# The central block's bidirectional scan: started from zero during the slot stage, the incoming states added afterwards

**Profiler page.** How to read it: one execution, slowest core, us unless ns; L and a number is a source line. 1 busy time by engine, 2 the same in 40 slices (tenths; PEclk the granted TensorE clock), 3 DMA queues, 4 the chain that set the end, 5 groups by cost and what they waited for, 6 DMA issues and landing times.

```text
span 692.6 us, 8454 instructions; the slowest of 8 cores (680.1 to 692.6 us)
## 1 busy us (share of the span) xinstructions
PE 590.1 (85%) x3110; PEld 508.4 (73%) x3110; DVE 521.5 (75%) x879; ACT 315.2 (46%) x522; POOL 371.3 (54%) x230
## 2 busy tenths in 40 slices
PE   4679987979489859888993989999999999999960
PEld 2258876957379849787572749999988989898850
DVE  1535984478485749974789777888888888888877
ACT  2234363029448777649831354333333334343330
POOL 0036685800686427975463266666666666656543
PEclk7559998789879979998997999999999999999996
DMA  8997874003024024141572255243434334344401
GB/s 243 328 300 238 250 237 184 0 1 122 2 93 150 4 93 154 61 147 61 159 274 74 98 175 183 93 151 122 152 121 147 128 131 140 124 136 138 149 35 61
DMA packets 23481, 94.52 MB, mean 136 GB/s; under 512 B 2704, under 2 KB 2832, under 8 KB 21136
## 3 DMA queue, kind: packets, MB, share of 16 engines
q1 hardware_dynamic: 22432, 90.31, 38.6%
q10 hardware_dynamic: 1008, 3.67, 1.6%
HBM read 92.92 MB, written 1.05 MB: 136 GB/s over the span
## 4 chain that ended last, share of the span: by engine, by line
DVE 37%; PE 31%; issue 12%; DMA 8%; POOL 6%; ACT 4%; SPq 1%; DVEq 0%; ACTq 0%; POOLq 0%
DVE work L1408 21%; PE ps L519 17%; DVE work L1390 6%; DMA work<-x_win 5%; PE ps L687 3%; POOL work L1470 3%; PE ps L635 3%; PE ps L650 3%; DMA work<-w_mix 2%; POOL work L1483 2%; DVE work L1129 2%; DVE work L1151 2%; ACT work L988 2%; PE ps L560 1%; PE ps L568 1%
## 5 line engine op out<-in xcount | busy, mean ns | idle before, releaser
L1450 POOL TENSOR_TENSOR ring<-work,ring 128x1024 fp32r<-128x1024 f32 x82 | 203.6, 2494 | 184.4 <-ACT ring L762 184.4
L519 PE MATMUL ps<-x,ring 128*128 128x384 f32 (+1 forms) x1344 | 248.0, 343 | 0.2 <-POOL ring L1450 0.2
L519 PEld LDWEIGHTS ps<-x,ring 128*128 128x128 f32 x1344 | 239.7, 191 | 9.7 <-POOL ring L1450 4.8
L1408 DVE SCALAR_TENSOR_TENSOR work<-ps,work 128x252 f32<-128x252 f32 (+1 forms) x352 | 167.1, 480 | 31.8 <-ACT work L988 21.6
L519 PE MATMUL ps<-x,keep 128*128 128x260 f32 (+2 forms) x864 | 116.3, 296 | 12.7 <-DVE work L1129 11.6
L519 PEld LDWEIGHTS ps<-x,keep 128*128 128x128 f32 x864 | 113.6, 194 | 14.4 <-DVE work L1129 11.8
L762 ACT ACTIVATE ring<-work 128x1024 fp32r<-128x1024 f32 x82 | 84.0, 1049 | 16.3 <-DMA work<-w_mix 16.3
L730 PE MATMUL ps<-ring,x 128*128 128x512 f32 x264 | 65.5, 397 | 8.7 <-POOL ring L1450 7.9
L1129 DVE SCALAR_TENSOR_TENSOR work<-ps,pars,work 128x256 f32<-128x256 f32 (+2 forms) x108 | 45.1, 481 | 31.9 <-ACT work L795 31.8
L730 PEld LDWEIGHTS ps<-ring,x 128*128 128x128 f32 x264 | 48.1, 188 | 23.4 <-issue 13.2
L635 PE MATMUL ps<-work 128*128 128x256 f32 (+2 forms) x176 | 53.2, 467 | 13.9 <-DVE work L1129 8.9
(11 more groups left out here) (148 smaller groups left out, 585.2 us busy)
## 6 DMA issues: line engine op xcount, KB each, us to landing
work<-w_up SPq DMA_DIRECT2D x44, 512.0 KB, 4.4
work<-w_ada SPq DMA_DIRECT2D x32, 512.0 KB, 6.9
work<-w_mix SPq DMA_DIRECT2D x24, 512.0 KB, 7.5
work<-w_down SPq DMA_DIRECT2D x22, 512.0 KB, 3.9
work<-x_slot SPq DMA_DIRECT2D x8, 1040.0 KB, 5.4
work<-w_ada SPq DMA_DIRECT2D x8, 1024.0 KB, 19.4
work<-gate ACTq DMA_DIRECT2D x7, 512.0 KB, 3.6
work<-rows SPq DMA_DIRECT2D x2, 1024.0 KB, 5.4
```

Source lines behind the costliest of these rows:

```text
L519: mm = pe.matmul(dst, w[:, a, k * P:(k + 1) * P], x[:, b, k, lo:lo + n], start=k == 0 and i == 0, stop=k == KT - 1 and i == 2)
L1408: v.scalar_tensor_tensor(out=part, in0=z_of(p, s)[:, dr:dr + OWN // GRID_W, at:at + w], scalar=tap_w[:, p, s, k:k + 1], in1=part, op0=ALU. ...
L1450: g.tensor_tensor(hi[:, 1], land[LAND_OF[i]], hi[:, 0].bitcast(F32), ALU.subtract).then_inc(w_lo, 1)
```

**Old kernel.**

| what | value |
|---|---|
| median of 3 runs | 692.65 us (691.75 to 692.67) |
| the profiled execution's own time | 694.48 us |
| span in that profile, slowest core (core 4) | 692.6 us (all cores 680.1 to 692.6) |
| TensorE matmul busy | 590.1 us (85%) |
| VectorE busy | 521.5 us (75%) |
| GpSimd busy | 371.3 us (54%) |
| ScalarE busy | 315.2 us (46%) |

**Reference program.**

```python
def _linear_scan(a, u, h0, reverse):
    """h_t = a_t * h_{t-1} + u_t along axis 1 (reverse: from the last position), start state h0 (B, C)."""
...
def _mixer(...):
...
    hc_f = _rglru(xr_c, *dir_f, None, False)
    hc_b = _rglru(xr_c, *dir_b, None, True)
    hl_f = _rglru(xr_l, *dir_f, hc_f[:, -1], False)
    hl_b = _rglru(xr_l, *dir_b, hc_b[:, 0], True)
    y_rg_l = (hl_f + hl_b).astype(h_lat.dtype) * jax.nn.gelu(rg_l)
    y_cv_l = _conv_group(cv_l, cg_l, conv_w, conv_b, conv_ln_g, conv_ln_b)
    out_lat = jnp.concatenate([y_cv_l, y_rg_l], axis=-1) @ w_out
```

**Modification.**

`zero_start` runs the window's scans from an initial state of zero, in place in `un_u`, at the end of loop passes SLOT0 + 2 (forward) and SLOT0 + 3 (backward). `decay_products` scans the decays alone, from 1, with a zero addend, in place in `un_a`, at the end of passes SLOT0 + 4 and SLOT0 + 5. At the end of the last pass (NB - 1) the two zero-start results are added and multiplied by the GELU gate, and both arrays of products are multiplied by it, in four operations of 128 x 1536. Once `from_at` is complete, each group needs two operations: product array times the forward state plus the sum, then the same with the backward state. All of this is on VectorE; GpSimd's two sums and two products of groups 0 and 1 are gone.

```diff
@@ -190,6 +190,7 @@
         from_part = sb("from_part", [P, GT])
         from_at = sb("from_at", [P, 2, GT])
         eps = sb("eps", [P, 1])
+        zero = sb("zero", [P, 1])
         mean_of_group = sb("mean_of_group", [P, P])
         stats = sb("stats", [P, 2, 2, 6])
         moments = sb("moments", [P, 5, 2])
...
@@ -482,7 +483,7 @@
             s.dma_start(x_tile, x_tok.rearrange("a p d -> p a d")).then_inc(tok_in, 16)
             for n in range(ADA_COLS + KT, ADA_COLS + KT + 4):
                 ada(n)
-            s.wait_ge(win_scan, 2 * GT)
+            s.wait_ge(win_mix, GT)
             s.dma_start(ln_rows, rows1[:, 2:4, :]).then_inc(ln1_in, 16)
             s.dma_start(tap_w, taps.rearrange("p (n s t) -> p n s t", s=2, t=TAP_N)).then_inc(taps_in, 16)
             s.wait_ge(g1_ready, 1)
...
@@ -947,7 +948,7 @@
             for i in range(2, GT):
                 high(AT[(W_OUT2, i)])
             for g in range(GT):
-                a.wait_ge(*((win_mix_p, 2 * (g + 1)) if g < 2 else (win_mix, 2 * (g - 1))))
+                a.wait_ge(win_mix, g + 1)
                 for x, hi in zip(pieces(h_win[0][:, g:g + 1]), y_pieces(y16[:, 0, GT + g:GT + g + 1, :])):
                     a.activation(hi, x, ACT.Copy).then_inc(rg_hi, 1)
 
...
@@ -1181,6 +1182,35 @@
                     for d, part in ((0, from_f[:, NS:NS + 1]), (1, from_b[:, 1:2])):
                         step(v.scalar_tensor_tensor(out=from_at[:, d, :], in0=end_of(u), scalar=part,
                                                     in1=from_at[:, d, :], op0=ALU.mult, op1=ALU.add))
+
+            def zero_start(d):
+
+                order = slice(None, None, -1) if d else slice(None)
+                for g in range(GT):
+                    h = un_u[d][:, g, :][:, order]
+                    v.tensor_tensor_scan(out=h, data0=un_a[d][:, g, :][:, order], data1=h, initial=0.0,
+                                         op0=ALU.mult, op1=ALU.add).then_inc(win_scan, 1)
+
+            def decay_products(d):
+
+                order = slice(None, None, -1) if d else slice(None)
+                v.wait_ge(win_scan, 2 * GT)
+                for g in range(GT):
+                    a_ = un_a[d][:, g, :][:, order]
+                    v.tensor_tensor_scan(out=a_, data0=a_, data1=zero[:].broadcast_to([P, WIN]), initial=1.0,
+                                         op0=ALU.mult, op1=ALU.add).then_inc(win_scan, 1)
+
+            def gate_with(d):
+
+                v.wait_ge(rg_out, GT)
+                v.wait_ge(win_scan, 4 * GT)
+                v.tensor_tensor(un_a[d], un_a[d], gelu_rg, ALU.mult).then_inc(win_part, 1)
+
+            def both_directions():
+                v.wait_ge(win_scan, 2 * GT)
+                v.tensor_tensor(un_u[0], un_u[0], un_u[1], ALU.add).then_inc(win_part, 1)
+                v.wait_ge(win_part, 1)
+                v.tensor_tensor(un_u[0], un_u[0], gelu_rg, ALU.mult).then_inc(win_part, 1)
 
             def row_columns():
                 v.wait_ge(row_cols, 1)
...
@@ -1253,6 +1283,15 @@
                     scans(u)
                 if q + 2 < NB:
                     x_parts(q + 2)
+                if q in (SLOT0 + 2, SLOT0 + 3):
+                    zero_start(q - SLOT0 - 2)
+                elif q in (SLOT0 + 4, SLOT0 + 5):
+                    decay_products(q - SLOT0 - 4)
+                elif q == NB - 1:
+                    v.wait_ge(rg_out, GT)
+                    both_directions()
+                    for d in range(2):
+                        gate_with(d)
                 if q == SLOT0 + 3:
                     v.wait_ge(cstd, 1)
                     v.reciprocal(conv_r0, conv_r0).then_inc(crecip, 1)
...
@@ -1277,20 +1316,13 @@
 
             inputs(NU - 1)
             scans(NU - 1)
-            for g in range(GT):
-                for d in range(2):
-                    order = slice(None, None, -1) if d else slice(None)
-                    v.tensor_tensor_scan(out=h_win[d][:, g, :][:, order], data0=un_a[d][:, g, :][:, order],
-                                         data1=un_u[d][:, g, :][:, order], initial=from_at[:, d, g:g + 1],
-                                         op0=ALU.mult, op1=ALU.add).then_inc(win_scan, 1)
-
-
             def rg_mix(g):
-                h = h_win[0][:, g, :]
-                v.wait_ge(win_scan, 2 * (g + 1))
-                link(win_mix, v.tensor_tensor(h, h, h_win[1][:, g, :], ALU.add))
-                v.tensor_tensor(h, h, gelu_rg[:, g, :], ALU.mult).then_inc(win_mix, 1)
-                count[win_mix] += 1
+                h = un_u[0][:, g, :]
+                v.scalar_tensor_tensor(out=h, in0=un_a[0][:, g, :], scalar=from_at[:, 0, g:g + 1], in1=h, op0=ALU.mult,
+                                       op1=ALU.add).then_inc(win_part, 1)
+                v.wait_ge(win_part, 5 + g)
+                v.scalar_tensor_tensor(out=h_win[0][:, g, :], in0=un_a[1][:, g, :], scalar=from_at[:, 1, g:g + 1], in1=h,
+                                       op0=ALU.mult, op1=ALU.add).then_inc(win_mix, 1)
 
             def rg_low(g):
                 v.wait_ge(rg_hi, 2 * (g + 1))
...
@@ -1299,13 +1331,13 @@
                                      y_pieces(y16[:, 1, one, :])):
                     v.tensor_tensor(lo, x, hi.bitcast(F32), ALU.subtract).then_inc(rg_lo, 1)
 
-            v.wait_ge(rg_out, GT)
-            rg_low(0)
-            rg_mix(2)
-            rg_low(1)
-            rg_mix(3)
-            rg_low(2)
-            rg_low(3)
+            v.wait_ge(win_part, 4)
+            for g in range(GT):
+                rg_mix(g)
+                if g >= 2:
+                    rg_low(g - 2)
+            rg_low(GT - 2)
+            rg_low(GT - 1)
 
 
             def gate_row(row, bank, done):
...
@@ -1555,13 +1588,6 @@
             for i in range(2, GT):
                 low(AT[(W_OUT2, i)])
 
-            g.wait_ge(rg_out, GT)
-            for i in range(2):
-                h = h_win[0][:, i, :]
-                g.wait_ge(win_scan, 2 * (i + 1))
-                g.tensor_tensor(h, h, h_win[1][:, i, :], ALU.add).then_inc(win_mix_p, 1)
-                g.wait_ge(win_mix_p, 2 * i + 1)
-                g.tensor_tensor(h, h, gelu_rg[:, i, :], ALU.mult).then_inc(win_mix_p, 1)
             g.wait_ge(rg_lo, 2 * GT)
             first = AT[(W_UP, NP)]
             for i in range(2):
```

More of the change, by code:

```diff
@@ L313, in hybrid_layer @@
                              "csilu", "conv_hi", "conv_lo"))
-        win_scan, win_mix, win_mix_p, rg_hi, rg_lo = (
-            sem(n) for n in ("win_scan", "win_mix", "win_mix_p", "rg_hi", "rg_lo"))
+        win_scan, win_part, win_mix, rg_hi, rg_lo = (
+            sem(n) for n in ("win_scan", "win_part", "win_mix", "rg_hi", "rg_lo"))
         crep_done, g1_ready, g2_ready = sem("crep_done"), sem("g1_ready"), sem("g2_ready")
@@ L841, in _ @@
             a.wait_ge(c_in, 16)
-            a.wait_ge(consts, 3)
+            a.wait_ge(consts, 4)
             a.activation(silu_pad[:, :, 0:2], silu_c[:], ACT.Silu).then_inc(silu_done, 1)
@@ L1509, in _ @@
             g.memset(eps[:], EPS1).then_inc(consts, 1)
+            g.memset(zero[:], 0.0).then_inc(consts, 1)
             g.memset(silu_pad, 0.0).then_inc(consts, 1)
```

**Effect.** The kernel now needs 1.8% more time.

The changed kernel takes 704.66 us, median of 4 runs (701.09 to 710.78), against 692.66 us (691.75 to 693.38). The ratio is 1.0183, with a 95% interval of 1.0111 to 1.0255: it is slower, by 12 us (7.7 to 17.7 us by the interval).

What follows compares the result with a forecast made beforehand. VectorE was taken to set the pace in the slot passes, with TensorE waiting for its taps. The terms 8.5 + 2.5 - 7.1 summed to +3.9 us; predicted 696.5 us, between 690.5 and 701.5.

Steps and rivals of the forecast that it cites:

- VectorE sets the pace in the passes of the zero-start scans, so their time passes to TensorE: Passes SLOT0 + 2 and + 3: eight added scans, 10.1 us, delay the gates; 1.5 us comes back, leaving +8.5 us.
- VectorE's pauses take up nearly all of the decay products: Next two passes: eight products, 10.1 us, nearly all taken up by VectorE's pauses of 3.8 and 4.8 us and shorter ones.
- The whole-window operations cost 2.5 us net (6.7 us, less 4.2 us for a pause and for less contention behind them): Last pass: four operations of about 1.7 us add 6.7 us; a 2.24 us pause and less GpSimd contention leave +2.5 us.
- The tail gains 7.1 us: Window's scans to the projection's recurrent half: 10.8 us becomes 3.7 us, by six two-operand steps and one split: -7.1 us.
- TensorE's convolution half is no limit: Projection: the convolution half, ended 10.72 us before the recurrent half, comes 8.5 us later but does not limit.
- The time could come out faster if the slots took in the zero-start scans: Slot passes: only 2 us of the scans left there, giving 690.0 us; faster by over 0.2% had chance 0.18.

**Why the forecast missed: a slower kernel was forecast rightly, at a third of the size.**

The main cause: the change puts 38.7 us of work on VectorE ahead of the last state (zero-start scans 11.7, decay products 17.9, whole-window operations 9.1 us) to shorten the tail behind it by 6.7 us. VectorE's taps release TensorE in the slot passes. Where the zero-start scans went VectorE had no pause; its later pauses (13.5 us) could not hold the decay products; and much of the new work runs beside GpSimd's, which makes both longer. Leaving out one part at a time shortened the stretch in question (on each core from VectorE's subtraction of the convolution's mean, in pass SLOT0 + 2, to the first residual product behind the output projection; 128.9 us before, 139.5 us after) by 8.1 us for the zero-start scans, 3.4 us for the decay products and 6.7 us for the whole-window operations; with all three left out it was 122.2 us. The parts add up to 18.2 us, and together they cost 0.9 us less; less the tail's 6.7 us that is the measured 10.6 us.

| term | forecast | measured |
|---|---|---|
| zero-start scans | +8.5 | +8.1 |
| decay products | 0 | +3.4 |
| whole-window operations | +2.5 | +6.7 |
| tail | -7.1 | -6.7 |
| overlap of the parts | 0 | -0.9 |
| sum | +3.9 | +10.6 |

- **VectorE sets the pace in the passes of the zero-start scans, so their time passes to TensorE.** Right: 8.1 us. That this lies so near the forecast 8.5 us is in part luck, as two errors cancelled (and 10.1 less 1.5 us is 8.6 us, not 8.5). The scans were priced at 1.27 us each, from the eight of before, a mean of scans alone and scans beside GpSimd. Alone one takes 0.95 us; the four forward ones, beside a product and a weight split of GpSimd, took 7.76 us and the four backward ones 3.92 us. Of the sum, 11.7 us and not 10.1, 3.6 us did not pass on, where 1.5 us had been estimated: the two pairs of products behind the scans took 2.71 and 2.47 us, and 4.87 and 2.92 us in the kernel without the scans.
- **VectorE's pauses take up nearly all of the decay products.** This step failed, by the price and not by the pauses. It set 10.1 us of products against pauses of 3.8 and 4.8 us and shorter ones. They took 17.9 us (one alone 0.93 us, the slowest 3.08 us), since GpSimd operations of 2.4 to 3.5 us ran beside both sets. In the kernel without them VectorE's pauses in these passes add up to 13.5 us, enough for 10.1 us but not for 17.9. These pauses, and about 1 us elsewhere, took in 14.5 us, and 3.4 us passed on. How much of the 3.4 us would be left if no GpSimd work met them was not tried.
- **The whole-window operations cost 2.5 us net (6.7 us, less 4.2 us for a pause and for less contention behind them).** This step failed, and it is the largest miss: 6.7 us net. Two took 1.75 us each, as forecast, the other two took 5.58 us together beside GpSimd's input product of 3.87 us, so the four took 9.1 us. The relief that was set against them came, and was larger: the pause of 2.24 us was filled, and the products of the last slot but one fell from 6.67 to 2.48 us. But GpSimd's two weight splits had only found something else to meet: the casts of the convolution part rose from 1.02 us to 5.32 us. With those splits cut to 8 columns the casts took 1.03 us and the stretch was 4.1 us shorter. A contention was booked as gone that had only moved.
- **The tail gains 7.1 us.** Right but for 0.4 us: with the tail alone the stretch fell by 6.7 us and the kernel took 686.44 us against 692.69 us (95% interval of the ratio 0.9893 to 0.9952). The two-operand steps take 0.6 us each, not 0.5, so 4.3 us instead of 3.7 lie between the first of them and TensorE's start.
- **TensorE's convolution half is no limit.** Right: in the changed kernel it starts 17.8 us later, counted from the mean's subtraction, and TensorE is still idle for 2.70 us ahead of the recurrent half, which starts when the first group's split is done.
- **The time could come out faster if the slots took in the zero-start scans.** They took in 3.6 of 11.7 us only, and moving the forward ones into a pause of VectorE of 8.6 us, a pass earlier, gained nothing either (157.5 us with and without the move, from GpSimd's input product ahead of them to the first residual product). In that pause VectorE waits for a chain that starts with GpSimd's modulation, and beside the scans the modulation took 9.11 us in place of 6.43 us.

The rest of the 12.0 us of the medians, 1.4 us, is less than the interval (7.7 to 17.7 us) can tell; its cause was not looked for. The differing times at which the cores reach the slot passes (up to 13 us apart in one profile) are large enough for it.

**What to carry to other kernels.**

Work that is moved ahead of a wait, off a short path, must be priced where it lands: with what the other engines do at that moment, and against whether the engine's next result is waited for. Here the tail gained 6.7 us and 17.3 us were lost ahead of it, on 38.7 us of new work. A pause of an engine is free only if the new work doesn't slow the engine that the pause waits for; follow the pause's own chain before filling it. And where a contention seems to go away because one instruction moves, look for the instruction that takes its place beside the other engine.

**What the runs showed of the hardware.**

A scan of 128 x 384 with both inputs in SBUF takes 0.93 to 0.95 us alone and up to 3.08 us beside a two-input product of GpSimd. That looks like waiting rather than slower work: in the changed kernel a scan started at 267.49 us ended 0.81 us after the GpSimd product did. GpSimd waits too: its product of 128 x 1024 took 3.02 us there and 2.39 us where the taps, with one input in SBUF and one in PSUM, ran beside it. The latter are these rows of the kernel before:

```profile
267.37 2.44 DVE L1129 SCALAR_TENSOR_TENSOR work<-ps,pars,work 128x256 f32<-128x256 f32 x6
267.47 2.39 POOL L1483 TENSOR_TENSOR work<-work 128x1024 f32<-128x1024 f32 x1
```

A cast with one input, which I had not reckoned with, suffers as well: two of 128 x 512 took 1.03 us alone and 5.32 us beside GpSimd. That agrees with the Trainium skill, "SBUF — State Buffer", section "Who interferes with whom", which counts casts among the operations that can, in their two-port modes, take the pair of ports shared with GpSimd.
